# Layer 1's gate and up projections: 20 of 22 pairs of tiles by seven block products

### Which function is being tuned?

```python
def swiglu(h, w_gate, w_up, w_down):
    return (jax.nn.silu(h @ w_gate) * (h @ w_up)) @ w_down
...
            h = rmsnorm(x, p["norm_ffn"]) * (1.0 + sc2) + sh2
            x = x + g2 * swiglu(h, p["w_gate"], p["w_up"], p["w_down"])
        return rmsnorm(x, final_norm), ctx_out
```

### What does the change do?

For 20 of the 22 hidden tiles of layer 1 (the first two stay as they were) the up and the gate tile are made together. The pair's weights are a block matrix, the two rows of blocks being up and gate, the two columns the low and the high four blocks of input features; the tokens are a block matrix too, low or high features by first or last 320 tokens. Eight block products become seven, each over four blocks of input features and 320 tokens, so 4 x 3 = 12 matmuls into one bank; four sums or differences of token blocks are made once by GpSimd (the T factors), and four sums of weight blocks (S1 to S4) by GpSimd for each pair. The three factors S1, S3, S2 and A11 lie in one slot's high and low parts, A12, S4 and A22 in the other's, and each is split when the product before it that used it is done. ScalarE and VectorE finish the sums of products from the banks. The chunks become five: two plain and four fast hidden tiles, then four times four fast ones; down panels are 512 columns wide in chunks of four. The stage is written out and no longer a loop. Some semaphores are shared elsewhere to make room for the new ones.

```diff
+        h_full = sb("h_full", [P, KT, N])
+        sb.at = tbuf_at
+        sums = sb("sums", [P, 3, 4 * P])
+        sb.at = scratch_at
+        sum4 = sb("sum4", [P, 4 * P])
...
+        LOW_K, HIGH_K = slice(0, 4), slice(4, KT)
+        FIRST_T, LAST_T = slice(0, HALF), slice(HALF, N)
+        T_PLACES = [(HIGH_K, LAST_T), (LOW_K, LAST_T), (LOW_K, FIRST_T), (HIGH_K, FIRST_T)]
+        T_OF = dict(zip(("T3", "T1", "T2", "T4"), T_PLACES))
+        FACTORS = ("S1", "S3", "S2", "A11"), ("A12", "S4", "A22")
+        FAST_CHUNKS = [(0, 2, 4)] + [(f, 0, 4) for f in range(6, FT, 4)]
+        FIRSTS = list(itertools.accumulate([0] + [fast for _, _, fast in FAST_CHUNKS]))
+        N_PAIRS = FIRSTS[-1]
+        PARTS_MADE = [(0, "P1")]
+        for i in range(N_PAIRS):
+            PARTS_MADE += [(i, "P6"), (i, "P7"), (i, "P5"), (i, "P2"), (i, "P3")]
+            PARTS_MADE += [(i, "P4"), (i + 1, "P1")] if i + 1 in FIRSTS else [(i + 1, "P1"), (i, "P4")]
+        part_at = {p: n + 1 for n, p in enumerate(PARTS_MADE)}
+        BY_ACT = [(i, name) for i in range(N_PAIRS) for name in ("seed", "U2", "P7", "C11", "C12")]
+        act_at = {p: n + 1 for n, p in enumerate(BY_ACT)}
+        SPLIT = [(0, "A11"), (0, "S")]
+        for i in range(N_PAIRS):
+            rest, follow = [(i, "A12"), (i, "S4")], [(i + 1, "A11"), (i, "A22"), (i + 1, "S")]
+            SPLIT += rest + (follow if i + 1 not in FIRSTS else [follow[n] for n in (1, 0, 2)])
+        split_at = {p: n + 1 for n, p in enumerate(SPLIT)}
+        BY_DVE = [(i, name) for i in range(N_PAIRS) for name in ("C22", "C21")]
+        dve_at = {p: n + 1 for n, p in enumerate(BY_DVE)}
...
+            def fast_ffn():
+                gate, up, down = (I[f"l1_w_{n}"] for n in ("gate", "up", "down"))
+                for f0, plain, fast in FAST_CHUNKS:
+                    for f in range(f0, f0 + plain):
+                        gate_up(gate, up, f * P)
+                    for f in range(f0 + plain, f0 + plain + fast):
+                        s = slot()
+                        for a, w in ((0, up), (SLOT // 2, gate)):
+                            dst = raw[s][:, a:a + SLOT // 2].rearrange("p (k n) -> p k n", n=P)
+                            ins = eng.dma_start(dst, kpn(w)[:, :, f * P:(f + 1) * P])
+                            ins.then_inc(S[f"raw_in{s}"], sp.up(f"raw_in{s}", 16))
+                    nf = plain + fast
+                    cols = W if nf == 6 else 2 * W
+                    for j in range(D // cols):
+                        panel(kpn(down)[:, f0:f0 + nf, j * cols:(j + 1) * cols], cols)
...
+            def fast_ffn():
...
+                factors = {name: [t[s0 ^ a][:, k * 4 * P:(k + 1) * 4 * P] for t in (w_hi, w_lo)]
+                           for a in range(2) for k, name in enumerate(FACTORS[a])}
+                tokens = {"B11": (h_hi, h_lo, LOW_K, FIRST_T), "B21": (h_hi, h_lo, HIGH_K, FIRST_T), "B22": (h_hi, h_lo, HIGH_K, LAST_T)}
+                tokens |= {name: (t_hi, t_lo, *T_OF[name]) for name in T_OF}
+                XB, YB = ([mix[:, b + i, 0:HALF] for i in range(2)] for b in (0, 2))
+                r0 = tile[0] % 2
+                WB = [acc[:, 2 * (r0 ^ i), 0:HALF] for i in range(2)]
+                def product(out, w, x, first):
+                    (wh, wl), (xh, xl, ks, cols) = factors[w], tokens[x]
+                    for k in range(4):
+                        for n, (a, b) in enumerate(((wh, xh), (wl, xh), (wh, xl))):
+                            last = mm(out, a[:, k * P:(k + 1) * P], b[:, ks.start + k, cols], start=first and k == n == 0,
+                                      stop=k == 3 and n == 2, skip_group_check=True)
+                    last.then_inc(S["part_made"], pe.up("part_made"))
+                def p1(i):
+                    if i >= 2:
+                        eng.wait_ge(S["bank_by_act"], act_at[i - 2, "C11"])
+                    eng.wait_ge(S["op_lo"], pe.next("op_lo"))
+                    product(XB[i % 2], "A11", "B11", True)
+                def pair_of(i, follows):
+                    X_, Y_, W_ = XB[i % 2], YB[i % 2], WB[i % 2]
+                    eng.wait_ge(S["op_lo"], pe.next("op_lo"))
+                    if i == 0:
+                        eng.wait_ge(S["h_ready"], pe.next("h_ready", 3))
+                    eng.wait_ge(S["bank_by_act"], act_at[i, "seed"])
+                    product(Y_, "S2", "T2", False)
+                    if i >= 2:
+                        eng.wait_ge(S["bank_by_dve"], dve_at[i - 2, "C21"])
+                    product(W_, "S3", "T3", True)
+                    eng.wait_ge(S["bank_by_act"], act_at[i, "U2"])
+                    product(Y_, "S1", "T1", False)
+                    eng.wait_ge(S["op_lo"], pe.next("op_lo"))
+                    product(X_, "A12", "B21", False)
+                    eng.wait_ge(S["op_lo"], pe.next("op_lo"))
+                    eng.wait_ge(S["bank_by_dve"], dve_at[i, "C22"])
+                    product(Y_, "S4", "B22", False)
+                    if follows:
+                        p1(i + 1)
+                    eng.wait_ge(S["op_lo"], pe.next("op_lo"))
+                    if i == 0:
+                        eng.wait_ge(S["h_ready"], pe.next("h_ready"))
+                    product(W_, "A22", "T4", False)
+                i = 0
+                for f0, plain, fast in FAST_CHUNKS:
+                    nf = plain + fast
+                    for f in range(plain):
+                        s = next_job()
+                        if f == 0:
+                            first_pair(s)
+                            for b in range(2):
+                                mm(YB[b], ident, squares[:, :, :].rearrange("p a b -> p (a b)")[:, 0:HALF], start=True, stop=True)
+                            continue
+                        tile_a(s, h_hi, h_lo, KT, 0)
+                        p1(0)
+                        tile_a(s, h_hi, h_lo, KT, P)
+                        for r in range(2):
+                            eng.wait_ge(S[f"acc_free{r}"], pe.now(f"acc_free{r}"))
+                    for n in range(fast):
+                        s = job[0] % 2
+                        job[0] += 1
+                        pe.skip(f"w_lo{s}")
+                        if n == 0 and f0:
+                            for r in range(2):
+                                eng.wait_ge(S[f"acc_free{r}"], pe.now(f"acc_free{r}"))
+                        pair_of(i, n < fast - 1)
+                        i += 1
+                    cols = W if nf == 6 else 2 * W
+                    for j in range(D // cols):
+                        s = next_job()
+                        for c in range(cols // P):
+                            d = j * (cols // P) + c
+                            if d == 1:
+                                eng.wait_ge(S["bank_by_dve"], dve_at[i - 1, "C21"])
+                            if d == KT - 1 and i < N_PAIRS:
+                                p1(i)
+                            tile_a(s, gq[:, :, 0, :], gq[:, :, 1, :], nf, c * P, cols, came="gu_ready" if d == 0 else None)
...
+                def high_of(name, src, i, product):
+                    if i:
+                        eng.wait_ge(S["part_made"], part_at[i - 1, product])
+                    act(high[name], src, ACT.Copy).then_inc(S["op_hi"], ac.up("op_hi"))
+                def a11(i):
+                    s = slot_of(i)
+                    eng.wait_ge(S[f"raw_in{s}"], ac.next(f"raw_in{s}", 32))
+                    high_of("A11", block(s, 2), i, "P1")
+                def three_sums(i):
+                    eng.wait_ge(S["sums"], 4 * i + 3)
+                    if i:
+                        eng.wait_ge(S["part_made"], part_at[i - 1, "P5"])
+                    act(w_hi[s0][:, 0:12 * P], sums[:, :, :].rearrange("p a n -> p (a n)"), ACT.Copy).then_inc(S["op_hi"], ac.up("op_hi"))
+                def a12_s4(i):
+                    high_of("A12", block(slot_of(i), 3), i, "P2")
+                    eng.wait_ge(S["sums"], 4 * i + 4)
+                    high_of("S4", sum4[:, :], i, "P3")
+                def gu_high(f):
+                    eng.wait_ge(S["gu32_ready"], ac.next("gu32_ready"))
+                    act(gq[:, f, 0, :], gu2[:, :], ACT.Copy).then_inc(S["gu_hi"], ac.up("gu_hi"))
+                def seed(i):
+                    eng.wait_ge(S["part_made"], part_at[i, "P1"])
+                    act(YB[i % 2], XB[i % 2], ACT.Copy).then_inc(S["bank_by_act"], ac.up("bank_by_act"))
...
+                def panel_high(n, *used):
+                    s = job[0] % 2
+                    job[0] += 1
+                    if used:
+                        eng.wait_ge(S["part_made"], part_at[used])
+                    eng.wait_ge(S[f"raw_in{s}"], ac.next(f"raw_in{s}", 32))
+                    act(w_hi[s][:, 0:n], raw[s][:, 0:n], ACT.Copy).then_inc(S[f"w_hi{s}"], ac.up(f"w_hi{s}"))
...
+                    if f0:
+                        seed(i)
+                    else:
+                        a12_s4(0)
```

(207 more changed lines are left out.)

99 lines of the change are left out of this document (77 added, 22 removed).

### What did one profiled run look like?

How to read it: one execution, slowest core, us unless ns; L and a number is a source line. 1 busy time by engine, 2 the same in 40 slices (tenths; PEclk the granted TensorE clock), 3 DMA queues, 4 the chain that set the end, 5 groups by cost and what they waited for, 6 DMA issues and landing times.

```text
span 2009.4 us, 31999 instructions
## 1 busy us (share of the span) xinstructions
PE 1927.8 (96%) x12974; PEld 1815.5 (90%) x12974; DVE 1169.4 (58%) x1836; ACT 568.8 (28%) x727; POOL 45.0 (2%) x80
## 2 busy tenths in 40 slices
PE   5999977989999999998999999999999999999998
PEld 4998756879999999997799899799798999999998
DVE  5977657687847765766565565565566223223235
ACT  2325732232212212224332332332333321221122
POOL 0001010000000000001010010010000000000000
PEclk8999989999999999999999999999999999999999
DMA  8521044315434443423122122122112213222311
GB/s 288 163 66 42 2 147 132 89 59 159 134 105 126 151 131 97 129 79 115 53 83 82 56 83 85 53 83 85 53 53 63 83 64 85 63 84 65 83 63 53
DMA packets 213535, 185.27 MB, mean 92 GB/s; under 512 B 10865, under 2 KB 198705, under 8 KB 213425
## 3 DMA queue, kind: packets, MB, share of 16 engines
q1 hardware_dynamic: 209504, 172.27, 27.7%
q0 software_dynamic: 3616, 11.29, 1.7%
q10 hardware_dynamic: 305, 0.10, 0.0%
HBM read 176.42 MB, written 7.21 MB: 91 GB/s over the span
## 4 chain that ended last, share of the span: by engine, by line
PE 86%; DVE 9%; ACT 2%; issue 2%; DMA 0%; ACTq 0%; DVEq 0%
PE acc L607 63%; PE acc L1095 4%; PE acc L1126 2%; PE acc L1142 2%; DVE tbuf L1755 2%; PE mix L1115 1%; PE mix L698 1%; PE mix L834 1%; PE mix L1095 1%; DVE w_lo L1619 1%; DVE h_lo L1705 1%; PE acc L850 1%; PE mix L682 1%; PE acc L864 1%; PE acc L644 1%
## 5 line engine op out<-in xcount | busy, mean ns | idle before, releaser
L607 PE MATMUL acc<-h_hi,w_hi 128*128 128x320 f32 x2144 | 494.7, 312 | 10.5 <-issue 3.6
L607 PE MATMUL acc<-h_lo,w_hi 128*128 128x320 f32 x2144 | 491.7, 311 | 5.5 <-DVE h_lo L1705 4.4
L607 PE MATMUL acc<-h_hi,w_lo 128*128 128x320 f32 x2144 | 490.7, 310 | 0.0
L1205 ACT ACTIVATE w_hi<-raw 128x2048 fp32r<-128x2048 f32 x112 | 214.3, 1914 | 653.2 <-PE acc L607 641.9
L607 PEld LDWEIGHTS acc<-h_hi,w_hi 128*128 128x128 f32 x2144 | 358.8, 189 | 15.7 <-issue 12.4
L607 PEld LDWEIGHTS acc<-h_lo,w_hi 128*128 128x128 f32 x2144 | 360.2, 189 | 8.4 <-DVE h_lo L1705 6.6
L607 PEld LDWEIGHTS acc<-h_hi,w_lo 128*128 128x128 f32 x2144 | 360.6, 189 | 0.0
L1619 DVE TENSOR_TENSOR w_lo<-raw,w_hi 128x2048 fp32r<-128x2048 f32 x112 | 256.6, 2291 | 164.3 <-ACT w_hi L1205 161.2
L1729 DVE SCALAR_TENSOR_TENSOR xT<-acc,mod,xT 128x128 f32<-128x128 f32 (+2 forms) x288 | 108.8, 433 | 161.5 <-PE acc L607 157.9
L1755 DVE SCALAR_TENSOR_TENSOR tbuf<-ada_raw,scond,tbuf 128x256 f32<-128x256 f32 x392 | 172.7, 482 | 7.0
L2125 DVE TENSOR_TENSOR gu<-silu_g,acc 128x640 f32<-128x640 f32 x44 | 36.1, 821 | 225.0 <-PE acc L607 221.9
(11 more groups left out here) (377 smaller groups left out, 2391.4 us busy)
## 6 DMA issues: line engine op xcount, KB each, us to landing
ada_raw<-in_l_w_ada_dram SPq DMA_DIRECT2D x68, 512.0 KB, 4.8
raw<-in_l_w_in_dram SPq DMA_DIRECT2D x64, 512.0 KB, 4.5
raw<-in_l_w_gate_dram SPq DMA_DIRECT2D x44, 512.0 KB, 4.0
raw<-in_l_w_up_dram SPq DMA_DIRECT2D x44, 512.0 KB, 5.2
raw<-in_l_w_down_dram SPq DMA_DIRECT2D x32, 512.0 KB, 4.5
raw<-in_l_w_out_dram SPq DMA_DIRECT2D x24, 512.0 KB, 4.5
raw<-in_l_w_ada_dram SPq DMA_DIRECT2D x18, 512.0 KB, 4.8
raw<-in_l_w_down_dram SPq DMA_DIRECT2D x16, 384.0 KB, 3.7
```

What stands on the lines that cost most here:

```text
L607: last = mm(acc[:, 2 * r + b, 0:HALF], w[:, k * cols + col:k * cols + col + P], x[:, k, b * HALF:(b + 1) * HALF], start=(k == 0 and n == 0 ...
L1205: act(w_hi[s][:, :], raw[s][:, :], ACT.Copy).then_inc(S[f"w_hi{s}"], ac.up(f"w_hi{s}"))
```

### How long did it take before?

| what | value |
|---|---|
| median of 3 runs | 2013.06 us |
| the profiled execution: its own time, its span | 2010.94 us, 2009.4 us |
| TensorE matmuls, busy | 1927.8 us (96%), 12974 instructions |
| VectorE busy | 1169.4 us (58%) |
| ScalarE busy | 568.8 us (28%) |
| GpSimd busy | 45.0 us (2%) |
| granted TensorE clock, mean | 0.986 of full speed |
| chain that ended last | PE 86%, DVE 9%, ACT 2%, issue 2% |

### Faster or slower?

The edit cost 0.53% of the run time.

| | median | runs |
|---|---|---|
| before | 2011.35 us | 8 (2005.19 to 2015.78) |
| after | 2021.91 us | 8 (2017.78 to 2025.89) |

The ratio is 1.0053, with a 95% interval of 1.0040 to 1.0067: the kernel became 0.5% slower, where 0.7% faster was forecast. The profiled execution after took 2021.99 us, with a span of 2020.4 us; the one before 2010.94 us and 2009.4 us.

The account below looks back on a forecast made before the run. The prediction took TensorE to bound layer 1's FFN: 35 us saved by fewer matmuls, some 20 us given back at joints and beginning, 15 us net. The likeliest time was 1998 us, range 1981 to 2017.

Parts of the forecast that it names:

- The worth of the matmuls: Layer 1's FFN: 84 matmuls a fast pair instead of 96, 240 fewer over 20 pairs, 35 us at 146 ns.
- 2 us at the beginning: Start of the stage: 2 us given back there, stated without working.
- The row of 1.04 us for 128x512: Profile row used to price GpSimd's four sums of 128x512 for each pair, 4.2 us a pair.
- VectorE's splits at a quarter of a panel's: Inside a pair: VectorE's low parts, scaled from the profile's split rows, about 4.5 us in a pair of 12.3 us.
- TensorE stays the bound: Inside a chunk: the three sums' split ends about 1 us before the product needing it, so TensorE remains the limit.
- The way to be slower that the prediction named: GpSimd's sums and VectorE slow each other until every pair waits 3 us: 60 us against 35, 2055 us with the joints.
- the 1.3 us of reading behind the last down tile: Start of each further chunk: waiting until both accumulator pairs are read, VectorE's three adds and their signals, 1.3 us.
- the front of the down projection: Each chunk's end: last product, its parts and the down panel come late against a four-block first down tile, about 2 us.
- The sums that stand before the reading of tile 4: Further chunks: the next pair's three sums, held until down tile 3 is done, precede tile 4's reading, about 1.5 us.
- the 20 us that the prediction gave back: Layer 1's stage: about 5 us at four joints and 2 us at the beginning, summed as some 20 us lost.
- 5 us at four joints: Joints between the chunks: late down panel, accumulator reading and late sums together, about 5 us at each of four.

### Why was the prediction wrong?

The main cause of the measured outcome: leaving out 240 matmuls did bring some 34 us, but the stage from the first gate and up pair to the final norm became 8.5 us longer (466.8 to 475.3 us), so some 43 us were given back where about 20 had been forecast, and the largest part of the excess is a start that waits for GpSimd, about 13 us where 2 us were allowed. The joints between the chunks took 21 us, TensorE's clock at half (1.2 GHz) behind two of their waits 3 us, and GpSimd and VectorE slowing each other inside the chunks 4.5 us. With GpSimd's token sums left out, its weight sums left out for 19 of 20 pairs and two waits at the joints moved, all in one kernel, the time was 1986.0 us against 2012.8 us before; that kernel's products are of other values, and it shows only where the time went.

- The worth of the matmuls, 35 us at 146 ns each, was right: with those three edits the stage got 23.2 us shorter and 11.2 us of waits were left in it.
- The failed step is the term of "2 us at the beginning". The prediction shows no working for it, and nothing that GpSimd does there is in its sum. The chain of work that ended last, from the start of the stage to the first fast product (start, length, what), reads:

```profile
1528.78 17.32 POOL h_full L2808 x16
...
1546.18 2.94 POOL h_full L2813
1549.12 3.39 POOL h_full L2814
...
1552.58 3.44 POOL h_full L2816
...
1556.09 2.97 POOL h_full L2818
1559.06 2.51 POOL sums L2826 x2
1561.56 1.26 POOL sums L2828
...
1562.85 1.49 ACT w_hi L1684
1564.34 2.32 ACT t_hi L1711 x2
...
1567.80 1.28 ACT t_hi L1711
...
1569.17 2.89 DVE t_lo L2509 x2
1572.07 0.74 DVE gu L2530
...
1572.96 3.27 PE mix L1147 x11
```

GpSimd makes h whole a second time in 17.3 us, then needs 12.8 us for four sums of 128x1280 and 3.8 us for three sums of weights, all one behind the other. ScalarE's splits stand in line for these, the plain tile's SiLU behind the first splits, and TensorE waits 9.8 us for the bank, then runs at half clock until 1577 us. With the token sums alone left out the kernel went from 2021.9 to 2006.1 us, and the wait from 9.8 to 1.0 us. The row of 1.04 us for 128x512 gives 2.6 us for 128x1280, times four 10.4 us; that, and the 16 instructions that make h, were never added up.
- In the sum GpSimd's adds were priced at 1.04 us each and VectorE's splits at a quarter of a panel's, as if neither touched the other. The row of 1.04 us is also of another kind, a multiplication whose second operand is broadcast: GpSimd's adds here took 1.27 to 1.33 us even when nothing held them up. A timeline inside a chunk (start, length; x2 is two in a row):

```profile
1588.48 0.69 DVE L2458 TENSOR_TENSOR w_lo<-raw,w_hi 128x512 fp32r<-128x512 f32 x1
...
1589.08 0.68 DVE L2458 TENSOR_TENSOR w_lo<-sum,w_hi 128x512 fp32r<-128x512 f32 x1
...
1590.33 3.03 POOL L2826 TENSOR_TENSOR sums<-raw 128x512 f32<-128x512 f32 x2 [6.63 <-ACT w_hi L1671]
...
1590.54 3.37 DVE L2458 TENSOR_TENSOR w_lo<-raw,w_hi 128x512 fp32r<-128x512 f32 x2
...
1593.32 1.73 POOL L2828 TENSOR_TENSOR sums<-sums,raw 128x512 f32<-128x512 f32 x1
...
1594.12 0.49 DVE L2489 TENSOR_TENSOR c<-c,mix 128x320 f32<-128x320 f32 x1 [0.21 <-DVE w_lo L2458]
```

While GpSimd is still, a split takes 0.69 us; with GpSimd adding, two take 3.37 us, and each add up to 1.73 us: whichever starts while the other runs lasts longer, as if they took turns. The Trainium skill, page "SBUF — State Buffer", section "Who interferes with whom", states that a VectorE instruction with two inputs in SBUF contends with a GpSimd instruction that reads SBUF; the trace agrees, 0.69 us against 1.7 us. Inside the chunks this cost ten waits, 2.8 us by their records and 4.5 us by the distance between matmuls, where none was expected: "TensorE stays the bound" was nearly true. The way to be slower that the prediction named, that the two engines slow each other until every pair waits 3 us on its three sums (60 us), had the right mechanism, but it was over ten times too large and at another place: TensorE waited for a subtraction of VectorE's that stood behind the slowed splits (L2489 above), and inside the chunks never for the three sums.
- The joints were read rightly in kind: the 1.3 us of reading behind the last down tile measured 1.4, the front of the down projection 1.3 us for "about 2". The sums that stand before the reading of tile 4 were mis-sized: 2.5 us for 1.5, at three joints, with two of the three waits followed by half clock, 3 us more. The chunk's joint (start, length):

```profile
1738.06 1.29 POOL L2828 TENSOR_TENSOR sums<-sums,raw 128x512 f32<-128x512 f32 x1
...
1739.38 1.49 ACT L1684 ACTIVATE w_hi<-sums 128x1536 fp32r<-128x1536 f32 x1 [4.43 <-POOL sums L2828]
...
1740.90 1.76 DVE L2463 TENSOR_TENSOR w_lo<-sums,w_hi 128x1536 fp32r<-128x1536 f32 x1 [3.97 <-ACT w_hi L1684]
1742.58 1.13 DVE L2020 SCALAR_TENSOR_TENSOR xT<-acc,mod,xT 128x128 f32<-128x128 f32 x3
...
1754.52 1.13 DVE L2020 SCALAR_TENSOR_TENSOR xT<-acc,mod,xT 128x128 f32<-128x128 f32 x3 [4.15 <-PE acc L665]
...
1755.81 0.39 PE L1147 MATMUL mix<-t_hi,w_hi 128*128 128x320 f32 x1 [1.40 <-DVEq L2023]
```

GpSimd's third sum ends at 1739.4 us, ScalarE's and VectorE's splits of the sums follow, and only then is the waiting down tile added to x. With VectorE's split moved two tiles later and TensorE's wait moved behind the first product, and nothing else changed, the kernel took 2005.0 us.

So the 20 us that the prediction gave back were 43. About 13 at the start, 21 at the joints by the distances between matmuls, 3 of half clock there and 4.5 inside the chunks make 42 of them. The prediction's own terms, 5 us at four joints and 2 us at the beginning, make 22 us and not 20, which would have given 2000 us: a small slip beside the 11 us at the start.

### What carries over to other kernels?

Before an idle engine is given work, add up all of its instructions in a row, above all those that run once at the start of a stage, and ask which in-order queue stands behind the last of them. Here a helper that read SBUF while VectorE worked on two operands from SBUF slowed both; price such work by a row where both run. Put what is needed late behind what is awaited now: moving two waits, without leaving anything out, turned 0.5% slower into 0.3% faster. Where a stage is made in a few long chunks, each joint between them is a term of its own.

### What did the runs show of the hardware?

VectorE's subtraction of 128x512 with both inputs in SBUF took 0.69 us alone and mostly 1.65 to 1.79 us when it started while GpSimd was adding; GpSimd's add took 1.27 to 1.33 us, and 1.73 to 1.75 us when it started while such a subtraction ran, as 34 of the 80 adds did. VectorE's subtraction of 128x320 with one input in PSUM took 0.49 us beside GpSimd's adds as without them. The Trainium skill, page "GPSIMD Engine Reference", section "3.1 Elementwise — side-by-side cycle accounting", gives 4497 ns for an add of 2048 elements on GpSimd and 2293 ns on VectorE; here the VectorE figure is met (2293 ns on average for the panel's split, a subtraction of 2048 elements), and a quarter of GpSimd's, an estimate of 1.12 us by that page, lies below the 1.27 us measured.

Behind waits of 2.5 us inside the down projection TensorE's clock fell to half in two of three cases in the run of the whole change, and in one of three in the run without the token sums: the same wait costs 0 or about 1.5 us more.
